# Three slots for split weights in a two-block transformer kernel, with the low half made in place

## The diff under test

There are now three slots. `W_raw` and `W_lo` are the same memory under two names: the raw unit lands where the low part will be, and GpSimd subtracts in place. The total of the buffers stays at six units. The load of unit n waits until TensorE has finished unit n - 3; the copy waits for the load alone. The loops of the merge and feed-forward parts over three rounds are written out on every engine, so that slot numbers are constants, and the spare instructions at their ends are gone.

```diff
+SLOTS = 3
...
-    W_raw = sb("W_raw", [P, 2, 2048])
-    W = two("W", [P, 2, 2048])
+    W_hi = sb("W_hi", [P, SLOTS, 2048], F32R)
+    before = ExitStack()
+    with before:
+        W_raw = sb("W_raw", [P, SLOTS, 2048], F32, before)
+    W = (W_hi, sb("W_lo", [P, SLOTS, 2048], F32R))
...
-        with sp.Fori(0, UNITS // 2) as i:
-            for s in range(2):
-
-                sp.wait_ge(w_lo, 2 * i + s + 1)
-
-                sp.dma_start(W_raw[:, s, :], dram["stream"][bass.ds(2 * i + s, 1)].rearrange(
-                    "a p n -> p (a n)")).then_inc(w_raw[s], 16)
...
+        for n in range(UNITS):
+            if n >= SLOTS:
+                sp.wait_ge(*consumed(n - SLOTS))
+            sp.dma_start(raw_of(n % SLOTS), dram["stream"][n]).then_inc(w_raw[n % SLOTS], 16)
...
-        def prep(b, l, k, after, step=0, back=0):
-
-            act.wait_ge(w_raw[k % 2], unit_fill(b, l, k) + 8 * step)
-            if after:
-                act.wait_ge(after[0].sem, after[0].at(*after[1:]) - back)
+        def prep(b, l, k):
+
+            n = unit(b, l, k)
+            act.wait_ge(w_raw[n % SLOTS], 16 * (n // SLOTS + 1))
             act.wait_ge(*own.last(1))
...
-            with act.Fori(0, 3) as f:
-                own.enter(f, ACT_STEPS_F)
-                down(36, 8 * f, "f", f)
-                up(39, 8 * f, "f", f, (b2.done, l, "d7", "f", f))
-                act.wait_ge(*own.last(1))
-                nc.scalar.activation(spare_a[:, :], ones[:, 0:1], ACT.Copy).then_inc(act_step, own.step())
-            own.leave(3)
+            for f in range(3):
+                down(36 + 8 * f)
+                up(39 + 8 * f, "f", f)
```

More of the change, by code:

```diff
@@ L94, in __init__ @@
     def __init__(self, sem):
-        self.sem, self.base, self.n, self.recent, self.outer = sem, 0, 0, [], []
+        self.sem, self.n, self.recent = sem, 0, []
     def step(self):
         self.n += 1
-        self.recent.append((self.sem, self.base + self.n))
+        self.recent.append((self.sem, self.n))
         return 1
@@ L225, in _build @@
     G, SC, TB, OB, NB = banks[0:2], banks[2:4], banks[4:6], banks[6], banks[7]
-    w_raw = [sem("w_raw0"), sem("w_raw1")]
+    w_raw = [sem(f"w_raw{n}") for n in range(SLOTS)]
     w_hi = sem("w_hi")
@@ L401, in unit, with slot_of, raw_of, consumed @@
         return l * (U1 if b == 1 else U2) + (k if b == 1 else DEPTH * U1 + k)
-    def unit_fill(b, l, k):
-        per, first = (U1, 0) if b == 1 else (U2, DEPTH * U1)
-        return l * (8 * per) + 16 * ((first + k) // 2 + 1)
+    def slot_of(b, l, k):
+        return unit(b, l, k) % SLOTS
+    def raw_of(slot):
+        return W_raw[:, slot, :]
+    def consumed(n):
+        if n < DEPTH * U1:
+            l, k = divmod(n, U1)
+            return b1.done.sem, b1.done.at(l, B1_CHUNKS[2 * k + 1])
+        l, k = divmod(n - DEPTH * U1, U2)
+        if k < 3:
+            count, name, seg, i = b2.done, ("kv1", "q01", "kr")[k], "", 0
+        elif k < 15:
+            i, jj, part = (k - 3) // 6, (k - 3) // 3 % 2, k % 3
+            count, name, seg = b2.done, (f"v{jj}0", f"g{jj}1", f"g{jj}3")[part], "h"
+        elif k in (15, 16):
+            count, name, seg, i = b2.done, ("lr1", "pl1")[k - 15], "mid", 0
+        elif k == 17:
+            count, name, seg, i = b2.sm, "p1", "", 0
+        elif k == 18:
+            count, name, seg, i = b2.done, "t1", "mid", 0
+        elif k < 25 and k % 2:
+            count, name, seg, i = b2.br, "1", "m", (k - 19) // 2
+        elif k < 25:
+            count, name, seg, i = b2.done, "t1", "m", (k - 20) // 2
+        elif k == 25:
+            count, name, seg, i = b2.br, "1", "m3", 0
+        elif k < 30:
+            count, name, seg, i = b2.done, f"o{2 * (k - 26) + 1}", "out", 0
+        elif k < 34:
+            count, name, seg, i = b2.done, f"u{2 * (k - 30) + 1}", "f0", 0
+        elif k < 58:
+            i, m = divmod(k - 34, 8)
+            count, name, seg = b2.done, ("d" if m < 4 else "u") + str(2 * (m % 4) + 1), "f"
+        else:
+            count, name, seg, i = b2.done, f"d{2 * (k - 58) + 1}", "f3", 0
+        return count.sem, count.at(l, name, seg, i)
@@ L421, in _ @@
+        for n in range(SLOTS):
+            sp.wait_ge(w_raw[n], 16 * len(range(n, UNITS, SLOTS)))
         for k in range(KT):
@@ L431, in _ @@
         n = 0
-        for first, times in [(w_lo, 2)] + [(c.sem, c.start) for c in COUNTS if c.start]:
+        for first, times in [(c.sem, c.start) for c in COUNTS if c.start]:
             for _ in range(times):
@@ L439, in _, with low_part @@
                 pool.sem_inc(first, 1)
[L440 to L447, removed]
+        def low_part(n, s):
+            pool.wait_ge(w_hi, n + 1)
+            for kt in range(KT):
+                part = slice(256 * kt, 256 * kt + 256)
+                ins = nc.gpsimd.tensor_tensor(W[1][:, s, part], W_raw[:, s, part],
+                                              W[0][:, s, part].bitcast(F32), ALU.subtract)
+            ins.then_inc(w_lo, 1)
+        with pool.Fori(0, UNITS // SLOTS) as i:
+            for s in range(SLOTS):
+                low_part(SLOTS * i + s, s)
+        for n in range(UNITS // SLOTS * SLOTS, UNITS):
+            low_part(n, n % SLOTS)
     def w_tile(part, s, kt, lo, n):
@@ L600, in begin_unit @@
         def begin_unit(b, l, k):
-            pe.wait_ge(w_lo, unit(b, l, k) + 3)
+            pe.wait_ge(w_lo, unit(b, l, k) + 1)
         for l in range(DEPTH):
@@ L630, in chunk @@
                 if name == "ck1":
-                    mm = token_major(pe, out, k % 2, c, tiles(NORMED))
+                    mm = token_major(pe, out, slot_of(1, l, k), c, tiles(NORMED))
                 elif name in ("o00", "o01"):
                     pe.wait_ge(b1.lo.sem, b1.lo.at(l, "yaz1"))
-                    pairs = chunk_pairs(k % 2, c, RAW)
+                    pairs = chunk_pairs(slot_of(1, l, k), c, RAW)
                     three(pe, out[:, :], pairs[:LAST_Y] + pairs[LAST_Y + 1:], more=True)
@@ L638, in chunk @@
                 elif name[0] == "o":
-                    mm = three(pe, out[:, :], chunk_pairs(k % 2, c, RAW))
+                    mm = three(pe, out[:, :], chunk_pairs(slot_of(1, l, k), c, RAW))
                 else:
-                    mm = three(pe, out[:, :], chunk_pairs(k % 2, c, RAW if name in ("av1", "au1") else NORMED))
+                    mm = three(pe, out[:, :], chunk_pairs(slot_of(1, l, k), c, RAW if name in ("av1", "au1") else NORMED))
                 mm.then_inc(b1.done.sem, 1)
@@ L701, in _ @@
             free_bank(0)
-            for mm in by_tiles(pe, 0, RAW, lambda kt: pe.wait_ge(b1.lo.sem, b1.lo.at(l, f"n{kt}")),
+            for mm in by_tiles(pe, slot_of(1, l, 0), RAW, lambda kt: pe.wait_ge(b1.lo.sem, b1.lo.at(l, f"n{kt}")),
                                {2: lambda: pe_sums(pe, b1, l, "n", (ACC1,)),
@@ L710, in _ @@
                 begin_unit(1, l, 1)
-                pairs = chunk_pairs(1, 0, RAW)
+                pairs = chunk_pairs(slot_of(1, l, 1), 0, RAW)
                 three(pe, TB[0][:, :], pairs[:KT // 2], more=True)
@@ L716, in _ @@
             begin_unit(1, l, 2)
-            for mm in by_tiles(pe, 0, NORMED, lambda kt: pe.wait_ge(b1.lo.sem, b1.lo.at(l, f"m{kt}")), out=SC):
+            for mm in by_tiles(pe, slot_of(1, l, 2), NORMED, lambda kt: pe.wait_ge(b1.lo.sem, b1.lo.at(l, f"m{kt}")), out=SC):
                 mm.then_inc(b1.done.sem, 1)
@@ L751, in _ @@
             for c in range(2):
-                three(pe, G[c][:, :], chunk_pairs(0, c, RAW, (LAST_Y,), LAST_Y), begun=True).then_inc(b1.done.sem, 1)
+                three(pe, G[c][:, :], chunk_pairs(slot_of(1, l, 14), c, RAW, (LAST_Y,), LAST_Y), begun=True).then_inc(b1.done.sem, 1)
             for k in range(1, 4):
@@ L762, in _ @@
                 pe.wait_ge(b1.free.sem, b1.free.at(DEPTH - 1, "o31"))
-            for mm in by_tiles(pe, 0, H, lambda kt: pe.wait_ge(b2.lo.sem, b2.lo.at(l, f"n{kt}")),
+            for mm in by_tiles(pe, slot_of(2, l, 0), H, lambda kt: pe.wait_ge(b2.lo.sem, b2.lo.at(l, f"n{kt}")),
                                {2: lambda: pe_sums(pe, b2, l, "n", (ACC2,) if l else (ACC2, ACCG)),
@@ L774, in _ @@
                     pe.wait_ge(b2.lo.sem, b2.lo.at(l, f"l{n - 2}"))
-                three(pe, G[c][:, :], chunk_pairs(k % 2, c, H)).then_inc(b2.done.sem, 1)
+                three(pe, G[c][:, :], chunk_pairs(slot_of(2, l, k), c, H)).then_inc(b2.done.sem, 1)
                 if name == "q00":
@@ L789, in _ @@
                     ju = unit(2, l, uk) + 6 * j
-                    slot = uk % 2
-                    pe.wait_ge(w_lo, ju + 3)
+                    slot = slot_of(2, l, uk)
+                    pe.wait_ge(w_lo, ju + 1)
                     def bank(count, name, back=0):
@@ L831, in _ @@
                     scores(0)
-                    pe.wait_ge(w_lo, unit(2, l, uk + 1) + 6 * j + 3)
+                    pe.wait_ge(w_lo, unit(2, l, uk + 1) + 6 * j + 1)
                     bank(b2.free, f"q{jj}0")
```

(134 more changed lines are left out.)

23 lines of the change are left out of this document (3 added, 20 removed).

## The computation

```python
for l in range(DEPTH):
    h = rms_norm(x, g_mix[l])
    proj = h @ w_in[l]
    ...
    merged = gates[:, :, 0] * y_pool + gates[:, :, 1] * y_mla + gates[:, :, 2] * y_lru
    x = x + merged @ w_out[l]
    h = rms_norm(x, g_ffn[l])
    x = x + jnp.square(jax.nn.relu(h @ w_ff1[l])) @ w_ff2[l]
```

## Where the time went without the edit

| what | value |
|---|---|
| median time | 2155.24 us |
| span of the profiled execution | 2152.5 us |
| TensorE busy | 1992.6 us (93%) |
| GpSimd busy | 1054.1 us (49%) |
| VectorE busy | 1169.0 us (54%) |
| ScalarE busy | 747.2 us (35%) |
| load of a raw unit, issue to landing | 4.8 us (median of 160) |
| copy to the high part | 1908 ns mean, 160 of them |
| one of eight subtractions of a unit | 858 ns mean, 1280 of them |

### Profiler output for the unedited kernel

How to read it: one execution, slowest core, us unless ns; L and a number is a source line. 1 busy time by engine, 2 the same in 40 slices (tenths; PEclk the granted TensorE clock), 3 DMA queues, 4 the chain that set the end, 5 groups by cost and what they waited for, 6 DMA issues and landing times.

```text
span 2152.5 us, 27204 instructions
## 1 busy us (share of the span) xinstructions
PE 1992.6 (93%) x9276; PEld 1649.2 (77%) x9276; DVE 1169.0 (54%) x2121; ACT 747.2 (35%) x1091; POOL 1054.1 (49%) x1301
## 2 busy tenths in 40 slices
PE   6889799889788999799999999989997999999997
PEld 5678677678677888687878888778886878888886
DVE  7885657875666554745433233665547454232325
ACT  3333434324423444423323223234444223232231
POOL 5524246333253444555555555634445565555553
PEclk9999899899999999899999999999998999999998
DMA  4112122112121212222222222212122222222221
GB/s 164 65 65 83 46 77 93 54 68 78 50 78 59 79 59 79 80 96 97 83 101 98 97 97 97 94 63 79 59 79 78 97 89 88 100 96 97 97 97 59
DMA packets 28030, 178.58 MB, mean 83 GB/s; under 512 B 3872, under 2 KB 4000, under 8 KB 7456
## 3 DMA queue, kind: packets, MB, share of 16 engines
q1 hardware_dynamic: 24192, 169.88, 22.6%
q10 hardware_dynamic: 3744, 7.45, 1.0%
HBM read 175.22 MB, written 2.10 MB: 82 GB/s over the span
## 4 chain that ended last, share of the span: by engine, by line
issue 42%; POOL 34%; PE 22%; DVE 1%; POOLq 0%; ACT 0%; DVEq 0%; ACTq 0%
POOL W_lo L445 34%; PE bank L459 22%; DVE X L1921 0%; POOLq L440 0%; PE bank L512 0%; PE bank L505 0%; POOLq L442 0%; POOL SPARES L436 0%; DVE L L2181 0%; ACT MRG_hi L1012 0%; DVE MRG_lo L1459 0%; DVE PRE L2223 0%; DVE TMP L1482 0%; DVE PRE L2191 0%; ACT PR L1363 0%
## 5 line engine op out<-in xcount | busy, mean ns | idle before, releaser
L445 POOL TENSOR_TENSOR W_lo<-W_raw,W_hi 128x256 fp32r<-128x256 f32 x1280 | 1052.2, 858 | 1066.8 <-ACT W_hi L1007 1066.8
L459 PE MATMUL bank<-H_hi,W_hi 128*128 128x512 f32 x1272 | 510.9, 402 | 20.1 <-POOL W_lo L445 17.5
L459 PE MATMUL bank<-H_lo,W_hi 128*128 128x512 f32 x1272 | 501.5, 394 | 0.0
L459 PE MATMUL bank<-H_hi,W_lo 128*128 128x512 f32 x1272 | 500.9, 394 | 0.0
L1007 ACT ACTIVATE W_hi<-W_raw 128x2048 fp32r<-128x2048 f32 x160 | 305.3, 1908 | 331.8 <-PE bank L459 299.9
L459 PE MATMUL bank<-Y_hi,W_hi 128*128 128x512 f32 x956 | 382.4, 400 | 17.4 <-ACT PR L1363 10.0
L459 PE MATMUL bank<-Y_lo,W_hi 128*128 128x512 f32 x956 | 377.5, 395 | 0.0
L459 PE MATMUL bank<-Y_hi,W_lo 128*128 128x512 f32 x956 | 376.9, 394 | 0.0
L459 PEld LDWEIGHTS bank<-H_hi,W_hi 128*128 128x128 f32 x1272 | 243.7, 192 | 76.8 <-POOL W_lo L445 21.7
L459 PEld LDWEIGHTS bank<-H_hi,W_lo 128*128 128x128 f32 x1272 | 242.5, 191 | 52.3
L459 PEld LDWEIGHTS bank<-H_lo,W_hi 128*128 128x128 f32 x1272 | 243.4, 191 | 47.9
(11 more groups left out here) (300 smaller groups left out, 2413.3 us busy)
## 6 DMA issues: line engine op xcount, KB each, us to landing
W_raw<-in_stream SPq DMA_DIRECT2D x160, 1024.0 KB, 4.8
BT<-in_bias ACTq DMA_DIRECT2D x8, 320.0 KB, 3.2
X<-in_x ACTq DMA_DIRECT2D x4, 512.0 KB, 10.1
out<-X SPq DMA_DIRECT2D x8, 256.0 KB, 2.2
BT<-in_rope ACTq DMA_DIRECT2D x2, 512.0 KB, 3.5
MC<-in_causal ACTq DMA_DIRECT2D x2, 256.0 KB, 3.6
MS<-in_window ACTq DMA_DIRECT2D x1, 321.0 KB, 11.2
NM<-in_columns ACTq DMA_DIRECT2D x1, 320.0 KB, 11.4
```

The source lines that it names most:

```text
L445: ins = nc.gpsimd.tensor_tensor(W[1][:, s, part], W_raw[:, s, part], W[0][:, s, part].bitcast(F32), ALU.subtract)
L459: mm = pe.matmul(out, lhs[a], rhs[b], start=(not begun and k == 0 and a == 0 and b == 0), stop=(not more and k == n - 1 and a == 1), skip_ ...
```

## Expected

TensorE was taken as the bound, so only its waits for weights could be won: 2155 - 18 (low-part waits) - 7 (normalisation and softmax) - 2 (written-out loops) = 2128 us, range 2106 to 2150.

## On the chip

The kernel needs nearly the same time, 0.48% less.

The changed kernel takes 2145.47 us (median of 4 runs, 2145.21 to 2146.29) against 2155.98 us for the kernel before on the same chip: 10.5 us less, ratio 0.9952 with a 95% interval of 0.9938 to 0.9965. The span of the profiled execution is 2143.8 us against 2152.5.

What follows compares the result with a forecast made beforehand.

Steps and rivals of the forecast that it cites:

- TensorE bounds the kernel: Whole kernel: TensorE is busy 1992.6 of 2152.5 us, so changed weight supply can win at most its waits for weights.
- 18 of the 26 us of TensorE's waits for low parts go: TensorE's waits for GpSimd's low parts, without the run's first unit: 18 of 26 us go directly with three slots.
- What stays, 8 us, stays in the up stages: Up stages: gain small, as the copy stands behind ScalarE's activation work; 8 of the 26 us estimated to stay overall.
- 7 us for copies no longer holding back normalisation and softmax: ScalarE: most of its 299.9 us of waiting is off the path; copies not delaying normalisation and softmax give 7 us.
- 2 us for the loops written out: Loops written out instead of looped: estimated to give 2 us.
- What is given back later in the kernel: No term in the sum; new waits from late loads, up to 18 us and 5 more, appear only in the slower case.
- The strongest way to the other side: Start: third megabyte delays x and first unit 5 us; late loads add waits; about 2165 us; chance of slower 0.10.

## Looking back

### Why the prediction was right about the sign and wrong about the size

The sum promised 27 us, and 10.5 came. The main cause of the 10.5 us: ScalarE's copy to the high part no longer waits until TensorE has finished the unit two before. With that one wait put back for all copies, and three slots and written-out loops kept, the kernel took 2153.97 us, ratio 0.9994 (0.9984 to 1.0003) to the kernel before, so the gain was gone. With it put back for the two copies of unit 18 of the second block alone, it took 2153.13 us, ratio 0.9986: these two places are worth about 7 us. There the copy stood 5.37 us (first layer) waiting for TensorE, and ScalarE, which executes in order, began the recurrence's work only behind it; TensorE's wait for that low part fell from 7.19 to 3.02 us in each layer.

Point by point:

- *TensorE bounds the kernel, so only its waits for weights can be won, and freeing the copy is what wins.* Right, by the two runs above.
- *18 of the 26 us of TensorE's waits for low parts go.* This term failed. By the names in the trace nothing went: 26.0 us before, 26.9 after. Part of that is naming. Before, two waits of 5.00 us were put down to a ScalarE activation that had ended some ten microseconds earlier (895.4 us, TensorE started at 905.73), while GpSimd's subtraction of unit 19 ended at 905.5; they too were waits for a low part, and the same two stand as 4.9 us under the low part's name after. Counted so, 36 us became 26.9, about 9 us less, 8.3 of them at unit 18.
- *What stays, 8 us, stays in the up stages.* The place was wrong. The up stages show hardly any such wait in either kernel; copy and subtraction behind the bank's read just fit there. Most of what stayed lies where the copy stands behind ScalarE's own work, with the raw unit long there, as at the first unit of the second block, where the wait was 3.90 us before and 3.89 after. Another 6 us, 3.02 at unit 18 in each layer, are GpSimd's own: it was still on unit 17 when the copy of unit 18 was ready. With the copy of unit 19 moved ahead in ScalarE's program, its waits of 4.9 us went, and 5.9 and 4.5 us of waiting for VectorE appeared 30 matmuls ahead of them, as VectorE's operations there, now beside GpSimd, took 1.2 us and not 0.69: 2142.85 us, not told apart from 2145.47.
- *7 us for copies no longer holding back normalisation and softmax.* The mechanism showed once: in the first block's second layer TensorE's wait for the attention operand fell from 9.95 to 5.67 us, where the copies no longer waited for TensorE; with the old wait put back for all copies it was 9.98 again. The profiled runs show 4.5 us there, and a lead that then wandered between 5.5 and 1.0 us and stood at 2.8 at 784 us. Less than half of the term was left.
- *2 us for the loops written out.* Nothing: the kernel before with written-out loops alone had a ratio of 0.9997 (0.9988 to 1.0007).
- *What is given back later in the kernel: put at nothing in the sum.* This was the other miss. The earlier copies let GpSimd run while VectorE prepared the next layer's parameters; eight of sixteen 128x2 operations there took about 0.65 us and not 0.16 (two of sixteen before), TensorE waited 6.69 us for a bank instead of 2.09, and its granted clock was 0.81 from 1082 to 1100 us, not 1.00: 7.0 us lost between 1079 and 1095 us. With the old wait put back for the one copy that feeds GpSimd there, all sixteen took 0.16 to 0.17 us, the wait was 3.79 us, and the kernel took 2139.36 us, ratio 0.9919 (0.9902 to 0.9935). So the collision is shown as a cause, and it is not the only one: by the traces 2.7 of the 4.6 us of longer waiting are the slower chain, and 1.9 the parameters' load, which landed 5.2 us after its issue and not 3.3. Issuing that load 21 us earlier alone did not help (2144.21 us), as the earlier chain met more of GpSimd's work. The prediction had asked what new waits the late loads of weights might bring, and not what the freed GpSimd would run into.
- *The strongest way to the other side: a third megabyte at the start delays x and the first unit.* The loads of x took 12.3 us to land against 10.1, but the first matmul started 0.5 us earlier.

On that collision the Trainium skill, "SBUF — State Buffer", section "Who interferes with whom", says that a VectorE instruction with two SBUF inputs contends with a GpSimd instruction that reads SBUF, and that the later one is blocked for the whole of the other's instruction. For the tensor_tensor operations of the chain the trace agrees: while GpSimd ran, the chain's operations started 0.67 to 0.70 us apart, the pace of GpSimd's pieces (5.51 us / 8 = 0.69). The tensor_scalar operations between them, with one tensor input, were as slow (0.65 to 0.67 us).

Left open: the smaller steps (1.3 us between 784 and 875 us, 1.5 between 888 and 1079, 1.1 after 1642 us) were not isolated, and neither was why the parameters' load landed later.

### What to carry to other kernels

When a wait is removed from an engine that executes in order, the gain lies only where other work of that engine, or its product, is last on the path: list those places from the trace before summing waits, and check which other wait appears when the first is served earlier. A wait named after an engine that had long been done belongs to whoever ended just before the waiting instruction started. And ask of every engine that is freed to run earlier what it will run beside: where one early unit on GpSimd ran beside VectorE's chain, with the chain's load landing late too, 7.0 of the 9.9 us that the change had won up to there were lost, and with that one unit held back the kernel took 2139.36 us and not 2145.47 (3.7 us of it at that place, by the profiled executions).

### What the runs showed of the hardware

- VectorE operations on only 128x2 elements, tensor_tensor and tensor_scalar with an immediate alike, took 0.16 to 0.17 us with GpSimd idle and 0.63 to 0.67 us beside its 128x256 subtractions. Operations on 128x512 elements (scalar_tensor_tensor) took 0.69 us and 1.17 to 1.21 us.
- With TensorE's wait at 6.69 us the granted clock was halved (1.2 GHz) for 6.8 us, from 1.7 us before the wait ended; with the wait at 3.79 us it was halved for 3.4 us, from 1.1 us after its end; with 2.09 us not at all.
- The same 256 KB load of constants ahead of the chain took 5.2 us to land in the changed kernel, 1.8 us behind the issue of a 1 MB weight load, and 3.3 us in the kernel before, 2.2 us behind one. No run isolated the reason.
